# The softmax division moved from the exponents to a diagonal that TensorE multiplies by

**Profiler page.** One profiled execution on the slowest core, in us unless ns is written; L12 is line 12 of the kernel. 1 busy time (PEld: TensorE's weight loads), 2 busy tenths in 40 slices (PEclk: granted clock), 3 DMA queues, 4 the chain that ended last, 5 costly groups with the idle time before them and its releaser, 6 DMA issues.

```text
span 2914.5 us, 32063 instructions
## 1 busy us (share of the span) xinstructions
PE 2729.1 (94%) x13070; PEld 2128.6 (73%) x13070; DVE 1099.4 (38%) x1802; ACT 863.7 (30%) x1209; POOL 991.1 (34%) x386
## 2 busy tenths in 40 slices
PE   8989999998989999998999998999969988799997
PEld 6757788875658888884788886888857724588885
DVE  3763411227524555544320314312253534521124
ACT  3353422322321222223331423222232232322221
POOL 5675344342230000001343442344344311344341
PEclk9999999999987999998999999999979987799998
DMA  4211223332110000001223322323222200132320
GB/s 137 58 30 48 98 89 100 101 109 67 58 49 1 1 1 1 1 1 46 91 96 101 100 89 73 102 93 96 87 64 87 87 0 29 58 94 95 101 92 39
DMA packets 124666, 194.41 MB, mean 67 GB/s; under 512 B 9077, under 2 KB 55626, under 8 KB 124394
## 3 DMA queue, kind: packets, MB, share of 16 engines
q1 hardware_dynamic: 123264, 189.12, 20.3%
q10 hardware_dynamic: 1258, 3.24, 0.3%
HBM read 190.25 MB, written 2.10 MB: 66 GB/s over the span
## 4 chain that ended last, share of the span: by engine, by line
PE 84%; DVE 9%; issue 3%; ACT 2%; POOL 1%; DMA 0%; DVEq 0%; SPq 0%; ACTq 0%; POOLq 0%
PE bank L515 21%; PE bank L517 20%; PE bank L516 20%; PE bank L1918 3%; PE bank L1937 3%; PE bank L1896 3%; PE bank L1924 1%; DVE h_lo L612 1%; PE bank L2517 1%; PE bank L2518 1%; DVE score L909 1%; POOL prob L1031 1%; DVE top L906 1%; DVE ssq L644 1%; PE bank L1961 1%
## 5 line engine op out<-in xcount | busy, mean ns | idle before, releaser
L498 POOL TENSOR_TENSOR w_lo<-raw,w_hi 128x2048 fp32r<-128x2048 f32 (+2 forms) x174 | 789.9, 4540 | 1304.0 <-ACT w_hi L467 1304.0
L515 PE MATMUL bank<-h_hi,w_lo 128*128 128x512 f32 x1832 | 737.2, 402 | 42.3 <-DVE h_lo L612 32.7
L517 PE MATMUL bank<-h_hi,w_hi 128*128 128x512 f32 x1832 | 723.1, 395 | 0.0
L516 PE MATMUL bank<-h_lo,w_hi 128*128 128x512 f32 x1832 | 722.8, 395 | 0.0
L467 ACT ACTIVATE w_hi<-raw 128x2048 fp32r<-128x2048 f32 (+2 forms) x174 | 327.2, 1881 | 799.2 <-PE bank L517 799.2
L515 PEld LDWEIGHTS bank<-h_hi,w_lo 128*128 128x128 f32 x1832 | 349.9, 191 | 152.3 <-DVE h_lo L612 38.2
L516 PEld LDWEIGHTS bank<-h_lo,w_hi 128*128 128x128 f32 x1832 | 350.6, 191 | 74.6 <-issue 3.9
L517 PEld LDWEIGHTS bank<-h_hi,w_hi 128*128 128x128 f32 x1832 | 349.7, 191 | 74.6
L515 PE MATMUL bank<-u_hi,w_lo 128*128 128x512 f32 x512 | 199.2, 389 | 0.0
L516 PE MATMUL bank<-u_lo,w_hi 128*128 128x512 f32 x512 | 199.2, 389 | 0.0
L517 PE MATMUL bank<-u_hi,w_hi 128*128 128x512 f32 x512 | 199.2, 389 | 0.0
(11 more groups left out here) (351 smaller groups left out, 3465.0 us busy)
## 6 DMA issues: line engine op xcount, KB each, us to landing
raw<-in_w_ffn_in SPq DMA_DIRECT2D x88, 512.0 KB, 4.7
raw<-in_mlp_w_up SPq DMA_DIRECT2D x32, 1024.0 KB, 5.5
raw<-in_mlp_w_down SPq DMA_DIRECT2D x32, 1024.0 KB, 5.0
raw<-in_w_ffn_out SPq DMA_DIRECT2D x20, 1024.0 KB, 5.1
raw<-in_rwkv_w_rkv SPq DMA_DIRECT2D x12, 1024.0 KB, 5.1
raw<-in_w_mix_in SPq DMA_DIRECT2D x12, 1024.0 KB, 5.1
raw<-in_dsa_w_in SPq DMA_DIRECT2D x8, 1024.0 KB, 5.3
raw<-in_dsa_w_o SPq DMA_DIRECT2D x8, 512.0 KB, 6.1
```

Of the source, the lines that this page charges most:

```text
L498: pool.tensor_tensor(k.Wl[w][:, 0:n], raw[:, 0:n], k.Wh[w][:, 0:n], ALU.subtract).then_inc(*s.w_lo.tick(i))
L515: pe.matmul(out, wl, xh, start=first, stop=False)
L516: pe.matmul(out, wh, xl, start=False, stop=False)
L517: return pe.matmul(out, wh, xh, start=False, stop=last)
```

**Timings so far.**

| | before |
|---|---|
| time, median of 3 runs | 2915.59 us |
| profiled execution, its own time | 2915.78 us |
| span in the profile | 2914.5 us |
| TensorE busy | 2729.1 us (94%) |
| VectorE busy | 1099.4 us (38%) |
| ScalarE busy | 863.7 us (30%) |
| GpSimd busy | 991.1 us (34%) |
| GpSimd multiplications by the inverted sums | 64, first start 167.8 us, last 244.9 us |
| turns on TensorE | 160, first start 169.7 us, last 247.0 us |

**Task.**

```
logits = einsum('btngd,btknd->btngk', qg, k_sel) * (HEAD_DIM ** -0.5)
logits = where(valid, logits, -inf)
p = softmax(logits, axis=-1)
o = einsum('btngk,btknd->btngd', p, v_sel)
return o.reshape(B, qb_len, ATT_HEADS * HEAD_DIM) @ w_o
```

**Patch.** A 128x128 tile for each of the four buffers and two heads, `inv_sum`, is added. GpSimd no longer multiplies the exponents: it writes the identity, multiplied row by row with the inverted sums, into that tile. TensorE no longer turns the block with a transpose against the identity, but multiplies the block of exponents, as the stationary operand, with that diagonal. Ahead of writing a diagonal GpSimd waits until the unit four before has been turned.

```diff
@@ dsa_memory
     k.Pm = [[sb(f"prob{i}{u}", [P, T]) for u in range(2)] for i in range(4)]
+    k.inv_sum = [[sb(f"inv_sum{i}{u}", [P, P]) for u in range(2)] for i in range(4)]
@@ attention_tensor
                 pe.wait_ge(*s.prob.at((m, u)))
                 for j in range(b + 1):
-                    mm = pe.transpose(out[:, j * P:(j + 1) * P], k.Pm[m % 4][u][:, j * P:(j + 1) * P], k.c("ident"))
+                    mm = pe.matmul(out[:, j * P:(j + 1) * P], k.Pm[m % 4][u][:, j * P:(j + 1) * P], k.inv_sum[m % 4][u][:, :],
+                                   start=True, stop=True)
                 mm.then_inc(*s.prob_turned.tick((m, u)))
@@ attention_gpsimd
-    for n, (q, b) in enumerate(UNITS):
+
+    for n in range(len(UNITS)):
         pool.wait_ge(*s.recip.at(n))
         for u in range(2):
-            p = k.Pm[n % 4][u][:, 0:WIDTH[b]]
-            pool.tensor_scalar(p, p, k.small[:, n % 8, 2, u:u + 1], None, ALU.mult).then_inc(*s.prob.tick((n, u)))
+            if n >= 4:
+                pool.wait_ge(*s.prob_turned.at((n - 4, u)))
+            pool.tensor_scalar(k.inv_sum[n % 4][u][:, :], k.c("ident"), k.small[:, n % 8, 2, u:u + 1], None,
+                               ALU.mult).then_inc(*s.prob.tick((n, u)))
```

**Estimate beforehand.** TensorE's own list was taken to all but bound the attention round: 2.2 us of second records less 1.06 us idle, 8 us over seven rounds, less about 1 us at the end, giving 2922.5 us, between 2915 and 2932 us.

**After the run.** About level: a run takes 0.34% more time than it did.

The kernel takes 2924.0 us with the change (median of 20 executions) against 2914.42 us before (20 executions beside them). The ratio is 1.0034, 95% interval 1.0023 to 1.0045: slower by about a third of a per cent. The profiled execution took 2924.04 us.

What follows compares the result with a forecast made beforehand.

Steps and rivals of the forecast that it cites:

- TensorE and not GpSimd all but bounds the round: Steady attention, 10.0 us round: TensorE busy 8.94 us, GpSimd 8.55 us and ending last in only one wait.
- GpSimd's work did shrink as reckoned: Steady attention: eight GpSimd operations of 0.609 us, 4.9 us a round in place of 8.55; its 0.22 us wait goes.
- the three waits for VectorE and ScalarE: TensorE's waits in a round, 0.25 us for VectorE, 0.19 and 0.40 us for ScalarE; longer turns eat them up.
- A round was to grow by 1.1 us: Steady attention: about 1.1 us more a round, 8 us over seven rounds between the first and the last.
- 2.2 us of second records: TensorE's turns: second pass of 20 blocks, about 0.11 us each, adds 2.2 us to a round.
- 1.06 us of idle time: TensorE's four short waits a round; their whole 1.06 us is the most that the round gives back.
- way to no loss: Merged turns of both heads save about 0.2 us a round, last units gain more; ends near 2918 us; within 0.2% given 0.36.
- the last units were to gain 1 us: End of the attention: about 1 us less because the last units no longer queue behind GpSimd.
- the sum said 7: Whole attention: 8 us more over seven rounds, less about 1 us at the last units.

**Why the prediction was right, and where its sum was off.**

The main cause of the loss is the second record of the float32 product. In the steady attention TensorE was busy for 8.94 of 10 us before the change, so there was 1 us to fill. The product needs two records of 0.11 us for every 128x128 block where the transpose needed one, 20 blocks a round. TensorE is now busy for 10.00 of 10 us and a round takes 10.99 us in place of 9.98. With the product alone, against the plain identity and with GpSimd doing its old work, the attention took 91.23 us against 83.92: the loss without the diagonal.

The Trainium skill says it in "Perfetto Trace Analysis", section "Transposes": "Ensure logical transpose operations use transpose, as opposed to a standard matmul." The traces agree: with standard products for its 160 transposes, and nothing else changed, the attention took 7.31 us longer.

Point by point. The prediction held that TensorE and not GpSimd all but bounds the round. That was right: with the diagonals alone, where GpSimd writes them, the turn stays a transpose of one record a block and the kernel leaves out the division, GpSimd's queue is gone and a round still takes 9.58 us in place of 9.98. GpSimd's work did shrink as reckoned: eight operations of 0.603 us, 4.8 us a round, where it was busy for 8.55 of 10 us. The relief is real while TensorE has gaps, for in that kernel the attention took 77.99 us, 5.9 us less. Once TensorE is full it is worth only the difference between 91.23 us (product alone) and 89.97 us (the whole change), 1.3 us, 1.1 of it at the end, where the last units no longer queue behind GpSimd.

The prediction let the three waits for VectorE and ScalarE be eaten up by the longer turns. That was right too: the kernel with the diagonals alone still has them (0.19, 0.25 and 0.40 us a round), the changed kernel has none.

The terms were near but not exact. A round was to grow by 1.1 us, 2.2 us of second records less 1.06 us of idle time, and grew by 1.01. Both terms were too small. From the start of a turn to the start of the next group, where that one didn't wait, the four turns of a round take 0.64 + 1.08 + 1.53 + 1.98 = 5.23 us with the change; at one record a block it is 0.36, 0.80 and 1.02 us for 2, 6 and 8 records, so about 2.8 us for the four of a round. By this estimate the second records cost about 2.5 us and the round got about 1.45 us back: besides the waits, also the time in which TensorE's last records run out ahead of a wait, which the prediction had only in its way to no loss, with 0.2 us a round. In the run with the diagonals alone that can be seen for the one wait for GpSimd: it was 0.22 us long, and the round became 0.40 us shorter without it. At the end the last units were to gain 1 us and gained 0.6. The attention came out 6.05 us longer where the sum said 7.

The whole kernel was to take 2922.5 us, 6.9 us over the 2915.59 us that the prediction started from, and took 2924.0, 9.6 us over the 2914.42 us of before beside it. The prediction had no term for the 3.5 us on top of the attention's 6.05, so that the total came within 1.5 us is partly luck: its attention was 1 us too dear and its starting time 1.2 us too high. Whether the change makes these 3.5 us isn't shown. The 95% interval of the 9.6 us goes from 6.7 to 13 us; when both kernels were run again the change cost 8.1 us, with an interval from 5.2 to 13.

The difference can be split, as an estimate, into span times granted clock and the rest, lost to a lower clock. Over 32 executions with the change and 46 of before, the change adds 6.0 us to the first (2774.5 against 2768.4; 95% about 1 us either way), which is the attention's 6.05 us, and 4.4 us to the second (147.7 against 143.3; about 2.6 us either way). But the executions of before were taken in two sets, and these by themselves lie 2.8 us apart in the second (142.2 and 145.0), so the 4.4 us is less sure than its interval says.

Whether and why the clock was granted less is open. A later start of the later stages alone doesn't explain it: the kernel with the diagonals alone left the attention 7 us earlier in its trace and lost 147.3 us, and the one with the product alone left it 6 us later and lost 142.5. In the traces the last third of the program took 1000.5 to 1001.5 us in four kernels (before, the product alone, the diagonals alone, before with 12 needless repeats of its last product) and 1003.8 to 1005.8 us in the other three (with the change, twice, and before with 6 repeats). Where it began doesn't sort them: 1913.8 us in the kernel before, 1913.5 us in the second run with the change, which took 5.1 us longer over it. What did come back in both sets with the change is the attention's part: 6.05 and 6.21 us in the traces, 6.6 and 5.1 us in span times clock.

**What to carry to other kernels.**

Taking work from an engine that is 85% busy pays only as far as the engine beside it, here TensorE at 89%, has room for what it is handed: count the idle time per round of the receiver first, and set the added work against it. A float32 transpose that becomes a product to carry a scale along doubles its records. Where every round repeats, read the waits of one round and ask of each whether longer work ahead of it would swallow it.

**What the runs showed of the hardware.**

A float32 transpose of 128x128 on TensorE is one record and a float32 product of the same shape two. In a row of them each record adds 0.11 us, though one by itself lasts 287 and 285 ns in the mean: records overlap. The weight load of a record took 191 ns in the product and 141 ns in the transpose, and the records follow each other every 0.11 us all the same. A whole group is 0.05 to 0.07 us longer with the product than with as many records of the transpose (0.71 against 0.66 us for 4, 1.16 against 1.09 for 8); whether the longer load is why isn't shown.

Executions of one kernel scatter by some 6 us (standard deviation, before), and most of it goes with the granted clock: span times clock scatters by 2.5 us. The last third of the program, busy time by engine, before:

```profile
core 0: us, PE busy (x) PEld busy (x) DVE busy (x) ACT busy (x) POOL busy (x), PEclk, DMA share, GB/s
...
1913.80:2914.50 1000.70, 912.97 (x3679) 689.80 (x3677) 333.31 (x437) 263.90 (x290) 360.47 (x123) 0.92 0.22 72
```

and with the change:

```profile
core 0: us, PE busy (x) PEld busy (x) DVE busy (x) ACT busy (x) POOL busy (x), PEclk, DMA share, GB/s
...
1918.90:2922.70 1003.80, 916.16 (x3679) 690.23 (x3677) 333.18 (x437) 263.87 (x290) 360.31 (x123) 0.92 0.23 72
```

The same 3679 records on TensorE are busy for 3.2 us longer, and the stretch is 3.1 us longer, though nothing in it was changed; the other engines are busy for as long as before. The granted clock reads 0.92 in both, too coarse for 3 us in 1000, so that these 3 us come from the clock is likely and not shown; it is a difference between two single traces, in code that the change left alone.
